# Fetching the weight stream of a hybrid attention and expert layer in rows of 4 KB in place of 8 KB

**Trace summary.** How to read it: one execution, slowest core, us unless ns; L and a number is a source line. 1 busy time by engine, 2 the same in 40 slices (tenths; PEclk the granted TensorE clock), 3 DMA queues, 4 the chain that set the end, 5 groups by cost and what they waited for, 6 DMA issues and landing times.

```text
span 386.9 us, 5350 instructions; the slowest of 8 cores (385.4 to 386.9 us)
## 1 busy us (share of the span) xinstructions
PE 263.1 (68%) x2132; PEld 175.0 (45%) x2132; DVE 217.0 (56%) x541; ACT 71.1 (18%) x181; POOL 100.0 (26%) x93
## 2 busy tenths in 40 slices
PE   2998789488899781996345561755607666667995
PEld 1575578255668771885223220422203222225764
DVE  0245368725641647286399669764698444444553
ACT  3333143022401020021412011100111000000102
POOL 0000003940010000042322840564316443344000
PEclk9999899699999897798865955865558555555999
DMA  7999999999999999999999999999999999999994
GB/s 198 321 340 334 343 340 339 338 339 319 344 338 337 342 340 341 351 328 317 350 336 343 341 337 346 340 341 311 345 337 342 344 345 336 342 340 313 345 307 158
DMA packets 18593, 127.15 MB, mean 329 GB/s; under 512 B 2100, under 2 KB 2614, under 8 KB 4232
## 3 DMA queue, kind: packets, MB, share of 16 engines
q0 software_dynamic: 9744, 69.21, 52.5%
q1 hardware_dynamic: 8496, 57.15, 43.9%
q10 hardware_dynamic: 328, 0.45, 0.4%
HBM read 126.54 MB, written 0.26 MB: 328 GB/s over the span
## 4 chain that ended last, share of the span: by engine, by line
DMA 46%; PE 27%; DVE 15%; issue 5%; SPq 3%; ACT 2%; POOL 2%; another core or an unknown queue 0%; DVEq 0%
DMA ring<-in_experts,idx 24%; PE ps L1117 9%; DMA ring<-in_ada_mix 8%; DMA ring<-in_gate_end 7%; DMA ring<-in_ada_rows 6%; PE ps L1305 4%; SPq L431 2%; PE ps L1060 2%; POOL ring L489 2%; DVE ring L949 1%; PE ps L1200 1%; PE ps L1014 1%; PE ps L1124 1%; PE ps L1169 1%; PE ps L1213 1%
## 5 line engine op out<-in xcount | busy, mean ns | idle before, releaser
L1305 PE MATMUL ps<-ring,diag 128*64 128x256 f32 x512 | 99.8, 540 | 78.4 <-DVE diag L957 77.7
L489 POOL DMA_INDIRECT ring<-in_experts,idx x64 | 74.2, 1160 | 161.3 <-PE ps L1305 88.0
L949 DVE SCALAR_TENSOR_TENSOR ring<-ring,hf_tok 128x1024 f32<-128x1024 f32 x64 | 80.1, 1253 | 63.3 <-DMA ring<-in_experts,idx 63.1
L1305 PEld LDWEIGHTS ps<-ring,diag 128*64 128x64 f32 x512 | 43.6, 187 | 131.1 <-DVE diag L957 107.0
L640 ACT ACTIVATE gel<-dot 128x1 f32<-128x1 f32 x64 | 13.0, 203 | 142.5 <-DVE ring L949 138.4
L696 DVE SCALAR_TENSOR_TENSOR ring<-ring,silu_row 128x1024 f32<-128x1024 f32 x28 | 33.1, 1221 | 10.7 <-DMA ring<-in_ada_rows 10.6
L957 DVE TENSOR_SCALAR diag<-fold,gel,gate 128x64 f32<-128x64 f32 x64 | 19.9, 311 | 1.4 <-ACT gel L640 1.4
L1117 PE MATMUL ps<-ring,hfd 128*64 128x128 f32 x256 | 17.8, 298 | 1.6 <-issue 1.5
L1060 PE MATMUL ps<-w_kva,x_t 128*128 128x192 f32 x96 | 17.6, 333 | 1.6 <-DVE w_kva L715 1.6
L1117 PEld LDWEIGHTS ps<-ring,hfd 128*64 128x64 f32 x256 | 16.4, 153 | 2.8 <-issue 2.7
L1117 PE MATMUL ps<-ring,h_own 128*64 128x128 f32 x288 | 17.5, 275 | 0.0
(11 more groups left out here) (237 smaller groups left out, 346.6 us busy)
## 6 DMA issues: line engine op xcount, KB each, us to landing
ring<-in_ada_rows SPq DMA_DIRECT2D x14, 1024.0 KB, 25.4
ring<-in_ada_mix SPq DMA_DIRECT2D x8, 1024.0 KB, 19.8
ring<-in_w_gate SPq DMA_DIRECT2D x8, 1024.0 KB, 28.4
ring<-in_wq SPq DMA_DIRECT2D x8, 1024.0 KB, 25.5
ring<-in_w_poolx SPq DMA_DIRECT2D x4, 1024.0 KB, 21.0
ring<-in_w_out SPq DMA_DIRECT2D x4, 1024.0 KB, 19.1
x_t<-in_x_t SPq DMA_DIRECT2D x4, 768.0 KB, 19.4
ring<-in_uq SPq DMA_DIRECT2D x2, 768.0 KB, 32.5
```

The source lines that it names most:

```text
L489: g.indirect_dma_start(out=ring[at % RING][:, :], out_offset=None, in_=a["experts"], in_offset=bass.IndirectOffsetOnAxis(ap=idx[:, s:s + 1 ...
L949: v.scalar_tensor_tensor(out=u, in0=u, scalar=1.0, in1=hf_tok[:, :], op0=ALU.mult, op1=ALU.mult, accum_out=dot[:, s:s + 1]).then_inc(dot_r ...
L1305: ins = mm(ps[half * OWN:(half + 1) * OWN, 2 + side, 0:D // 4], diag[s % 4][:, :], rows[:, at:at + D // 4], start=(s == 0), stop=(s == SLO ...
```

**Timings so far.**

| | before |
|---|---|
| device time, median of 3 runs | 390.18 us (390.02 to 393.13) |
| span of the profiled execution, slowest core | 386.9 us |
| spans of the 8 cores | 385.4 to 386.9 us |
| PE busy | 263.1 us, 68% |
| DVE busy | 217.0 us, 56% |
| POOL busy | 100.0 us, 26% |
| ACT busy | 71.1 us, 18% |
| read from HBM by the core | 126.54 MB |
| DMA share of the chain that ended last | 46% |

**Reference program.**

```python
mod = silu(c) @ w_ada + b_ada                  # six vectors of 1024; the same for c_ctx
h = modulate(rmsnorm(x, g_mix_pre), sh_m, sc_m)
proj = h @ w_in                                # kv 192 | q 256 | pool 1024 | two gates 2048
k_nope, v, k_rope = mla_kv(proj[..., :KV_IN], g_kv_lora, w_ukv)
q_nope, q_rope = mla_q(proj[..., Q_OFF:POOL_OFF], g_q_lora, w_uq)
attn = latent_attention(q_nope, q_rope, k_nope, k_rope, v)   # 512 + 256 keys, 8 heads
y = merge_branches(proj, attn, w_pool, pool_scale, w_out)    # gates * (attention, pooling)
x_mid = x + gt_m * rmsnorm(y, g_mix_post)
hf = modulate(rmsnorm(x_mid, g_ffn_pre), sh_f, sc_f)
# PEER: per token 8 heads choose 16 of 16384 experts each (top 16 of two sets of 128 keys,
# then top 16 of 16 x 16 sums); out = sum over 128 experts of gelu(u . hf) * softmax * v
x_new = x_mid + gt_f * rmsnorm(peer_ffn(hf, peer_wq, peer_keys, peer_u, peer_v), g_ffn_post)
```

**Change tried.** The host lays each chunk of the stream out as two halves, one after the other in memory: the first holds the first half of every partition's row, the second the other half. The DMA of a chunk then reads 256 rows of half the length (4 KB for most chunks, 3 KB for `uq`, 2 KB for `uk` and `uv`), and writes them to the same places in the ring as before. The bytes, the order, the number of DMAs and their waits are those of before. The gathers of the experts, `gate_end`, `x_t` and `w_kv` are left alone.

```diff
+HALVES = 2
@@ chunk()
-            w = a[name].shape[2]
+            w = HALVES * a[name].shape[3]
             return ring[AT[name, i] % RING][:, 0:w].rearrange("p (a b) -> p a b", a=parts)
@@ sync
                 wait_free(sp, at)
-                w = a[name].shape[2]
-                sp.dma_start(ring[at % RING][:, 0:w], a[name][i]).then_inc(ring_in[at % RING], 16)
+                w = HALVES * a[name].shape[3]
+                sp.dma_start(ring[at % RING][:, 0:w].rearrange("p (b f) -> p b f", b=HALVES),
+                             a[name][i].rearrange("b p f -> p b f")).then_inc(ring_in[at % RING], 16)
@@ _layout()
+    for name in {n for n, _, _ in STREAM}:
+        n, _, w = shared[name].shape
+        shared[name] = shared[name].reshape(n, P, HALVES, w // HALVES).transpose(0, 2, 1, 3)
```

**Forecast.** The prediction took the kernel to be bound by its transfers, with the DMA engines always busy over the stream. It summed 390.2 + 1.5 (added packets) + 0.3 (SyncE's issues) = 392.0 us, with a range of 387.0 to 397.5 us.

**Effect.** Run time went up by 0.82%.

Beside each other, the changed kernel took 394.55 us in the median and the kernel before 392.31 us (15 runs each). The ratio, which leaves disturbed runs out, is 1.0082 with a 95% interval of 1.0064 to 1.0100, or 3.2 us more on 392.31 us. The two medians by themselves are only 2.2 us apart; the kernel before spread from 390.0 to 394.5 us. A second comparison on one chip, with the same two kernels, gave 1.0084 (1.0052 to 1.0116), with medians of 390.08 and 393.23 us, 3.2 us apart.

A forecast was written before the change was run, and what follows sets the result against it.

The forecast's parts named there:

- the transfers bound the kernel: Over the stream, DMA engines are 100% busy at 335 to 336 GB/s; rate changes go almost fully into the total.
- 416 more packets for each engine: In the stream, the change adds 52 x 128 = 6,656 packets, 416 for each of 16 engines, and removes no bytes.
- a fixed part of about 12 ns: Time per packet on its DMA engine, 1 to 25 ns left open; paid in full for 416 packets, 5.0 us.
- a line through the mean packets of two queues: Queue q1, 320 ns for 6.7 KB, and q10, about 75 ns for 1.4 KB, give the fixed time per packet.
- a limit on the memory's side: Over the stream, packet handling can run behind it; only a quarter to a third of 5.0 us counted, 1.5 us.
- the rate was flat at 335 GB/s in two stages: Same rate from two queues, in stream and gathers, taken to look like memory setting the limit.
- SyncE's issues: May take longer with 256 rows, but its queue waited 44.5 us for TensorE: under 0.5 us, at the start.
- way to a clear loss: Engines, not memory, set the rate; 16 to 20 ns a packet adds 7 to 8 us, about 397.5 us.

**Why the prediction was right, and which of its steps was mis-sized.**

The main cause of the loss: a packet (one row moved by one DMA engine) takes about 9 ns on its engine on top of the time of its bytes, and in this kernel the 16 engines are busy all the time, so each added packet is paid. The change gave every engine 416 more packets. 416 x 9 ns is 3.7 us, and the kernel became 3.2 us slower (1.0082, 1.0064 to 1.0100). In the trace a packet of 8 KB took 309 ns in the median, one of 4 KB 159 ns and one of 2 KB 84 ns, and at the same DMA share of 1.00 the rate from 20 to 160 us fell from 339 to 329 GB/s. With 720 added packets an engine (rows of a quarter's length, 2 KB for most, in 30 of the 52 chunks) the kernel took 7.7 us more, 10.7 ns a packet; the stream's queue had 6.1 us of it on each engine, 8.5 ns a packet. With 1,248 added packets (such rows in all 52 chunks) that queue took 12.4 us more than whole rows did on the same chip, 9.9 ns a packet. The Trainium skill's page "DMA: Bandwidth & Descriptors", section "Why small descriptors are slow (HBM only)", has a fixed overhead of about 3 cycles for each packet inside the DMA engine. The trace agrees that there is a fixed part; at the 850 MHz of the page's section "Specifications" 3 cycles are an estimate of 3.5 ns, and the measured 9 ns decide.

Point by point:

- The prediction had the transfers bound the kernel, so that the engines' rate over the stream goes into the total. Right. The DMA share was 0.99 to 1.00 before and after in the stream.
- It counted 416 more packets for each engine, with a fixed part of about 12 ns. The count was exact: the stream's queue went from 8,496 to 15,152 packets. The fixed part came from a line through the mean packets of two queues, one of them with a share rounded to 0.4%, the other with 944 packets of 4 bytes among its 8,496; by the median packet it is 9 ns. The stream's queue took 4.6 us more on each engine, 11 ns for an added packet, as the means hold the wait for memory too.
- It let most of the 5.0 us (416 x 12 ns) vanish behind a limit on the memory's side, and kept 1.5 us. This is the step that was mis-sized: 3.2 us came. The memory does hold packets up, by 385 against 309 ns at 8 KB, but this wait adds to the fixed part and does not hide it: the mean 4 KB packet took 198.8 ns, and two of them make 397.5 ns, 12 ns more than one of 8 KB (385.3 ns). That the rate was flat at 335 GB/s in two stages proved nothing about it, since both stages moved packets of the same 8 KB.
- It put SyncE's issues at under 0.5 us, 0.3 us in the sum. No cost was found, but the picture was not right. With twice the rows SyncE is held in its issues (3.0 us in the median for a `wq` chunk, 0.33 us before), and the last chunk is issued 14 us later. It costs nothing here: with rows of 8 KB and issues held back as far (the last at 158.4 us), the time was that of the kernel before (1.0001, 0.9976 to 1.0026), as 5 MB in the queue feed the engines as well as 10 MB.
- Its way to a clear loss was a fixed part of 16 to 20 ns, paid in full. It was paid in full, at 9 ns.

The total of 392.0 us was forecast from 390.2 us, a step of 0.5%; 0.8% was measured. Part of that nearness is luck: the fixed part was taken too high, and the share of it that is paid too low. A quarter to a third of 9 ns would have been about 1 us, and 12 ns paid in full 5.0 us.

What the halves' places in memory do was also tried. With both halves side by side, and the same packets, the kernel was no faster than the change (1.0137 against 1.0084 on one chip), so their distance is not the cause. Whether that layout is itself slower by 1 us is not settled.

**What to carry to other kernels.**

Where the DMA share of a stretch is 1.00, count packets: each one cost about 9 ns on its engine on top of its bytes here, so that rows of 4 KB lose 3% of the rate against rows of 8 KB, and rows of 2 KB about 8% (309 ns against 4 x 84 = 336 ns in the medians; 335 GB/s against 309 to 314 measured on one chip). Take that price from the medians of two packet sizes in the trace, and do not expect slow memory to hide it. Keep whole rows above all for transfers that meet another queue's long packets: with rows of 2 KB throughout the kernel lost 22 us, with whole rows for the chunks that come last 7.7 us.

**What the runs showed of the hardware that was not expected.**

- What SyncE's queue takes goes more by rows than by bytes: up to 1,351 rows were outstanding with rows of 8 KB, 1,655 with 4 KB and 2,179 with 2 KB, which are 10.5, 6.8 and 4.5 MB. Near that the issuing instruction itself takes 2 to 8 us. It shows as busy time of SyncE's queue and not as a wait. The number is not the same in the three, and what sets it is open. Issues held back as far with rows of 8 KB cost nothing.
- Two queues share an engine by packets and not by bytes. In the change, between 185 and 190 us, the stream's queue moved 9 packets beside 194 of the gathers; one in 556 ns is about the time of one 4 KB and one 8 KB packet (199 + 385 = 584 ns) on one engine. The last `ada_rows` packet landed at 192.5 us, against 178.2 us before. With rows of 2 KB throughout, the last one landed at 221.5 us, the gathers had no free buffers, and the engines' share on the slowest core fell to 0.70 for 50 us; the kernel took 22 us more in all. With whole rows for `wq` and `ada_rows`, whose last chunk was also issued 23 us earlier, the share was 0.99 again. The Trainium skill's page "DMA: Bandwidth & Descriptors", section "Queues, rings and completion order", has each engine take turns between its queues packet by packet, with 9 to 17 descriptors as typical of a packet. The trace agrees on the turns, and has them at one row each: the last rows of the stream most often started 461 ns apart in the change and 386 ns with rows of 2 KB, about one row of the stream and one of the gathers at their medians (159 + 309 = 468 and 84 + 309 = 393 ns).
